# Straddling attention values: two copies inside SBUF in place of a second projection

## The diff under test

The three windows that straddle two tiles are no longer computed by the projection. When the attention begins, two DMAs write `va_mid` from `va`: its first 64 partitions from the upper half of tiles 0 to 2, its last 64 from the lower half of tiles 1 to 3. They stand in the queue ahead of the bias loads. TensorE waits for both before the first value product of tile 1.

```diff
         outs = [(vb[:, t, :], VB_W, 4 + t) for t in range(NT)]
         outs += [(va[:, t, :], VA_W, t) for t in range(NT)]
-        outs += [(va_mid[:, w, :], VA_W, NT + w) for w in range(NT - 1)]
...
-                starts = [t * P for t in range(NT)] + [CHUNK + w * P for w in range(NT - 1)]
+                starts = [t * P for t in range(NT)]
...
+        mid_in = layer_sem("va_mid_in")
...
             @block.sync
             def _(sp):
+
+                sp.dma_start(va_mid[0:CHUNK, :, :], va[CHUNK:P, 0:NT - 1, :]).then_inc(mid_in, 16)
+                sp.dma_start(va_mid[CHUNK:P, :, :], va[0:CHUNK, 1:NT, :]).then_inc(mid_in, 16)
                 for t in range(NT):
...
                     if kind == "A":
+                        if t == 1 and g == 0:
+                            pe.wait_ge(mid_in, 32)
                         o = (g % 2) * HD
```

## The program it belongs to

```python
def chunk_band(t, n_back):                      # own chunk and n_back chunks before it
    ...
def sliding_window_gqa_sinks(q, k, v, sinks):   # branch A, 16 query heads, 4 key/value heads of 64
    kb = chunk_band(k, A_BACK)                  # A_BACK = 1
    vb = chunk_band(v, A_BACK)
    scores = einsum('bnqhgd,bnkhd->bnhgqk', qc, kb) * (HEAD_DIM ** -0.5)
    ...
    out = jnp.einsum('bnhgqk,bnkhd->bnqhgd', probs, vb)
...
def hybrid_layer(...):
    qa, ka, va, qb, kb, vb, qm, gate_pre = jnp.split(x @ w_in, offsets, axis=-1)
    ...
    ya = sliding_window_gqa_sinks(qa, ka, va, sinks)
    yb = chunked_relpos_attention(qb, kb, vb, rel_bias, positions)
    ym = memory_cross_attention(qm, mk, mv)
    merged = gates[0] * (ya @ w_br_a) + gates[1] * (yb @ w_br_b) + gates[2] * (ym @ w_br_m)
    x = layer_norm(ALPHA * x + merged @ w_out, ln1_g, ln1_b)
    x = layer_norm(ALPHA * x + peer_ffn(x, ...), ln2_g, ln2_b)
```

## Where the time went without the edit

| | before |
|---|---|
| median of 3 runs | 4176.3 us (4175.55 to 4178.52) |
| profiled execution, its own time | 4171.12 us |
| span in the profile | 4168.6 us |
| PE (TensorE matmul) busy | 3512.8 us, 84% |
| DVE (VectorE) busy | 2527.4 us, 61% |
| POOL (GpSimd) busy | 1684.8 us, 40% |
| ACT (ScalarE) busy | 847.2 us, 20% |
| mean granted TensorE clock | 0.929 |
| `bias_even<-bias_rows`, issue to landing | 7.0 us median |
| `bias_odd<-bias_rows`, issue to landing | 8.1 us median |

### One profiled run, no edit

How to read it: one execution, slowest core, us unless ns; L and a number is a source line. 1 busy time by engine, 2 the same in 40 slices (tenths; PEclk the granted TensorE clock), 3 DMA queues, 4 the chain that set the end, 5 groups by cost and what they waited for, 6 DMA issues and landing times. The chain is left out here.

```text
span 4168.6 us, 37670 instructions
## 1 busy us (share of the span) xinstructions
PE 3512.8 (84%) x11312; PEld 1944.3 (47%) x11312; DVE 2527.4 (61%) x6612; ACT 847.2 (20%) x2379; POOL 1684.8 (40%) x1326
## 2 busy tenths in 40 slices
PE   6999998799877777778879899979988877788776
PEld 4776787344333333333348668854433333333332
DVE  3327334567777777787631653346777778777774
ACT  1235322111111111111112443211111111111111
POOL 0433444244444444444424234432444444454442
PEclk8999999999999999998889999989999899988998
DMA  8220222599999999999922112247999999999996
GB/s 204 86 85 23 84 98 82 227 399 406 420 420 420 420 413 420 413 406 420 416 96 92 62 36 96 96 180 272 405 416 420 420 420 416 417 413 417 407 420 281
DMA packets 192323, 1213.42 MB, mean 291 GB/s; under 512 B 20368, under 2 KB 26528, under 8 KB 60192
## 3 DMA queue, kind: packets, MB, share of 16 engines
q0 software_dynamic: 147456, 1073.81, 62.8%
q1 hardware_dynamic: 44704, 137.70, 10.4%
HBM read 1201.99 MB, written 9.44 MB: 291 GB/s over the span
## 5 line engine op out<-in xcount | busy, mean ns | idle before, releaser
L1213 POOL DMA_INDIRECT uv_ring<-uv_tab,idx_all x1024 | 1191.3, 1163 | 1525.7 <-PE psum L1489 1411.0
L1324 DVE CUSTOM_DVE_ANT_0 uv_ring<-uv_ring,x 128x1024 f32<-128x1024 f32 x1024 | 1233.7, 1222 | 570.0 <-DMA uv_ring<-uv_tab,idx_all 569.4
L1488 PE MATMUL psum<-uv_ring,diag 128*128 128x512 f32 x2048 | 1171.3, 656 | 473.4 <-ACT diag L1456 472.7
L1489 PE MATMUL psum<-uv_ring,diag 128*128 128x512 f32 x2048 | 1129.0, 635 | 0.0
L1488 PEld LDWEIGHTS psum<-uv_ring,diag 128*128 128x128 f32 x2048 | 402.5, 206 | 1077.1 <-ACT diag L1456 651.0
L1489 PEld LDWEIGHTS psum<-uv_ring,diag 128*128 128x128 f32 x2048 | 421.8, 206 | 552.3 <-issue 552.3
L1456 ACT ACTIVATE diag<-ident,weight 128x128 f32<-128x128 f32 x1024 | 338.8, 392 | 469.3 <-DVE weight L1341 256.8
L1448 ACT ACTIVATE th<-z_in 128x4 f32<-128x4 f32 x256 | 52.3, 204 | 1622.8 <-DVE z_in L1329 1622.5
L531 POOL TENSOR_TENSOR w_lo<-raw_mw,w_hi 128x1024 fp32r<-128x1024 f32 x96 | 229.7, 2392 | 320.0 <-POOLq L530 320.0
L1471 PE MATMUL psum<-xT,wq 128*128 128x512 f32 x512 | 251.8, 617 | 29.0 <-DMA wq<-w_q 27.5
L531 POOL TENSOR_TENSOR y_lo<-raw_w,y_hi 128x1024 fp32r<-128x1024 f32 x56 | 136.3, 2435 | 252.4 <-POOLq L530 252.4
(11 more groups left out here) (208 smaller groups left out, 3841.3 us busy)
## 6 DMA issues: line engine op xcount, KB each, us to landing
raw_mw<-w_merge SPq DMA_DIRECT2D x96, 512.0 KB, 3.4
raw_w<-w_proj SPq DMA_DIRECT2D x56, 512.0 KB, 3.4
wq<-w_q SPq DMA_DIRECT2D x32, 576.0 KB, 7.7
uv_ring<-uv_tab,idx_all POOLq DMA_INDIRECT x1024, 17.0
wm<-w_mem SPq DMA_DIRECT2D x4, 2048.0 KB, 21.0
bias_rows<-ext_sb SPq DMA_DIRECT2D x1, 5120.0 KB, 55.4
bias_odd<-bias_rows SPq DMA_DIRECT2D x2, 2048.0 KB, 8.1
bias_even<-bias_rows SPq DMA_DIRECT2D x2, 1536.0 KB, 7.0
```

The lines of the kernel that those rows point to most:

```text
L1213: nc.gpsimd.indirect_dma_start(ring[:, slot, :], None, uv_rows, bass.IndirectOffsetOnAxis(ap=idx_all[:, unit, k:k + 1], axis=0)).then_inc( ...
L1324: done = mark(nc.vector.tensor_tensor_reduce(u, u, tokens, 1.0, 0.0, ALU.mult, ALU.add, z[:, g % 2, k:k + 1]))
L1488: pe.matmul(acc(tile, 0), d, v[:, 0:512], start=False, stop=last)
L1489: pe.matmul(acc(tile, 1), d, v[:, 512:1024], start=False, stop=last).then_inc(row_free, 1)
```

## Expected

TensorE was taken as the bound in the projection's last two weight units. 4176.3 - 17.3 (dropped matmuls) + about 0.7 (copies) = 4159.7 us; predicted 4159.5 us, range 4153.5 to 4165.

## Measured

The kernel needs nearly the same time, 0.39% less.

The kernel after takes 4161.63 us (median of 8, 4153.35 to 4166.45); beside it the kernel before takes 4178.14 us (median of 8, 4175.55 to 4180.52). The ratio is 0.9961, with a 95% interval of 0.9951 to 0.9970: faster by 16.5 us. The profiled execution took 4160.81 us.

What follows compares the result with a forecast made beforehand.

Steps and rivals of the forecast that it cites:

- The main cause: Last two projection weight units: dropping 72 TensorE matmuls per layer saves 8.6 us per layer, 17.3 us for both.
- The pace of a matmul: Last two projection weight units: 168 matmuls of 256 columns run back to back, 20.03 us over 167 steps, 0.120 us each.
- TensorE would stay last: Projection end: it moves up by 8.6 us, less than the 11.2 us by which TensorE trailed key and value loads.
- The last of the two 256-column weight units: Projection end: its split ends at 264.80 us, the shorter first unit at 266.6 us, so nothing waits for weights.
- The copies: Attention start: two 192 KB copies ahead of the bias load add 1.6 us of issues; about 0.7 us in the sum.
- The forecast loss: Attention start: perhaps 0 to 1 us lost per layer, as the delayed bias load has about 2 us of room.
- The strongest case against: Attention start: copies hold the queue some 15 us, bias 13 us late per layer, 4185 us; slower given 0.03.
- The evictions: Projection end: the six copies out of PSUM are hidden but the last, and another copy takes its place.
- The sum: Whole kernel: 4176.3 - 17.3 + about 0.7 = 4159.7 us.

## Looking back

### Why the prediction was right

**The main cause.** The time fell from 4178.14 to 4161.63 us, by 16.5 us, because TensorE no longer runs 72 matmuls of 256 columns per layer at the end of the projection, where it is the last to finish. In the trace each matmul there costs 0.120 us, start to start, with a granted clock of 1.00 (2.4 GHz); the stretch of 256-column matmuls shrank from 20.03 to 11.39 us in one layer and from 20.03 to 11.40 us in the other, 17.3 us together. With the matmuls alone put back (results left in PSUM, the copies kept) the kernel took 4178.76 us against 4176.66 us for the kernel before, ratio 1.0004 (0.9995 to 1.0014). With the 72 matmuls of each layer run twice instead of dropped, the stretch grew to 28.67 us and the time to 4197.92 us, ratio 1.0045 (1.0028 to 1.0061). The time follows this one quantity in both directions.

**The pace of a matmul.** The prediction took the pace from the distance between starts and not from the length of a record, 0.28 us, which would have given 40 us for the 144 matmuls. The measured stretches confirm the pace. The Trainium skill, page "TensorE: Matmul & The Clock Gate", section "Back-to-back issue gap", puts the isolated gap on a warm array at N / 2.4 + 2.5 ns, which for 256 columns would be an estimate of 109 ns; the trace has 120 ns here, in a stream of weight loads and matmuls, and the measurement decides.

**TensorE would stay last.** At the end of the projection stage the queue that issues most DMAs waits first for the loads of the memory's keys and values, then for TensorE. The prediction said that TensorE trailed those loads by 11.2 us, so they would not take over when 8.6 us went. After the change the queue still waits 2.6 us for TensorE after the loads (2.9 us in the second layer). The last of the two 256-column weight units was to be ready before the first, now shorter, was used up; in the trace it is, by about 1.8 us, and the 256-column matmuls run without a gap.

**The copies.** The prediction put the two copies inside SBUF at about 0.7 us in all, because the bias load behind them would start about 1.6 us later with some 2 us of room. This small term was mis-sized, and by a misread row. The 7.0 us taken for the landing is the median of the 1536 KB bias loads, which come later; the load right behind the copies is the 512 KB one, and it landed in 4.1 us in the kernel before, so the room was 4.9 us. Also, the row at 291.19 us that was called the first reader is a MEMSET on the tile; it waits for the load like a reader, and the first read follows at 291.71 us. With the copies the load goes out 1.25 us later than without them and lands in 5.3 us; 2.9 us of room are left. With the copies and the wait for them taken out the kernel took 4159.92 us, against 4159.29 us with them, and in the first layer the first bias work came 10.79 us after the last matmul either way. The forecast loss did not show; a price of up to a few us lies below what these times can tell. The strongest case against, a bias late by 13 us per layer, would have needed copies that hold the queue for some 15 us; they land in 2.8 to 3.4 us. The Trainium skill, page "DMA: Bandwidth & Descriptors", section "Rules for kernel authors", advises to issue a DMA early, compute, and wait on its semaphore late; the trace agrees, since the copied values are first read 43 us after the first copy's issue, and nearly 40 us after both have landed.

**The evictions.** Six copies out of PSUM also went. The prediction counted nothing for them, as each hid under TensorE except the last, which another copy replaces. The kernel with the matmuls put back but not these evictions was no faster than the kernel before, 4178.76 against 4176.66 us; by its interval they can have cost at most 2 us more than the copies inside SBUF, which that kernel also ran.

**The sum.** The forecast started from 4176.3 us for the kernel before, which measured 4178.14 us beside the kernel after. As a difference, 17.3 us less the mis-sized 0.7 us is 16.6 us, and the two comparisons of the kernel after gave 16.5 us and 17.4 us (4176.66 - 4159.29). Their intervals, 0.9951 to 0.9970 and 0.9940 to 0.9970, cannot tell 16.6 from 17.3 us, so the agreement of the medians is no proof of the last microsecond.

### What to carry to other kernels

Before costing dropped work, find what the stage's end waits for and by how much: here the stage's last wait, 11.2 us for TensorE after the loads had landed, showed both that the matmuls were on the path and how much could be saved in a layer before the loads took over. Price a stream of pipelined matmuls by the distance between starts. A layout change between partitions that was bought with repeated matmuls can go to a DMA inside SBUF when its first reader is far away, but look up, for the transfer that follows it in the queue, when that very one lands and is first touched. A tile name can stand in several rows of a page, one for each size, and the row of another size gives a wrong landing: here 7.0 us in place of 4.1 us.

### What the runs showed of the hardware

- Two copies inside SBUF of 192 KB each, 3 KB per partition moved to the other half of the partitions, took 0.50 to 0.59 us each to issue and landed in 2.8 to 3.4 us. The 512 KB bias load right behind them landed in 5.3 us in place of 4.1 us in the first layer, and in 4.4 us in place of 4.0 us in the second.
- A profile is one execution. Over the twelve attention stretches of six profiles, the same work took 145.4 us at a granted clock of 0.95 and 152.6 us at 0.89; for one and the same kernel it took 146.7 us at 0.95, 149.2 us at 0.93 and 150.7 us at 0.91. The first pair of profiles differs by 9.6 us where the medians differ by 16.5 us.
- In the first layer, all three profiles without the 72 matmuls needed 10.79 us from the last projection matmul to the first bias work, and the three with them 10.29 to 10.31 us. In the second layer the first three needed 10.00 to 10.37 us and the others 9.87 to 10.31 us, so the half microsecond does not repeat. What makes it was not settled.
